# A hybrid decoder step: load order, a full tile of new value rows, strided head copies and moved small operations around the sample's softmax

**Trace summary.** How to read it: one execution, slowest core, us unless ns; L and a number is a source line. 1 busy time by engine, 2 the same in 40 slices (tenths; PEclk the granted TensorE clock), 3 DMA queues, 4 the chain that set the end, 5 groups by cost and what they waited for, 6 DMA issues and landing times.

```text
span 414.3 us, 8767 instructions; the slowest of 8 cores (409.6 to 414.3 us)
## 1 busy us (share of the span) xinstructions
PE 397.9 (96%) x3615; PEld 376.6 (91%) x3615; DVE 182.0 (44%) x565; ACT 138.1 (33%) x326; POOL 46.9 (11%) x85
## 2 busy tenths in 40 slices
PE   6998999999999999998999899899999999999986
PEld 6998999999999999776777658899999999999986
DVE  2583043032541111677882651376656556100174
ACT  3552856130030000455653324354333333211161
POOL 2330080030010002054211000000000000000000
PEclk9899999999999999996999999999999999999999
DMA  7948931325251229349999933999988888889401
GB/s 191 287 140 223 301 102 47 94 74 170 89 169 39 72 76 263 119 136 257 303 323 322 327 153 119 302 339 362 312 289 288 290 278 263 271 290 303 169 0 55
DMA packets 29319, 84.99 MB, mean 205 GB/s; under 512 B 4004, under 2 KB 11368, under 8 KB 27872
## 3 DMA queue, kind: packets, MB, share of 16 engines
q1 hardware_dynamic: 27552, 75.08, 57.1%
q0 software_dynamic: 1584, 9.34, 7.5%
q10 hardware_dynamic: 144, 0.02, 0.1%
HBM read 82.93 MB, written 1.49 MB: 204 GB/s over the span
## 4 chain that ended last, share of the span: by engine, by line
PE 84%; DMA 6%; DVE 5%; issue 1%; SPq 1%; ACT 1%; DVEq 0%; ACTq 0%
PE pp L980 34%; PE pp L612 27%; DMA x_in<-in_x_t 4%; PE pp L663 4%; PE pp L991 2%; PE pp L743 2%; PE pp L827 2%; PE pp L798 2%; PE pp L772 2%; PE pp L637 1%; DMA keep<-in_keep 1%; PE pp L844 1%; DVE probs L1503 1%; PE pp L807 1%; DMA w_raw<-in_w_kv 1%
## 5 line engine op out<-in xcount | busy, mean ns | idle before, releaser
L612 PE MATMUL pp<-x_hi,w_hi 128*128 128x344 f32 (+1 forms) x144 | 46.6, 324 | 0.0
L612 PE MATMUL pp<-x_hi,w_lo 128*128 128x344 f32 (+1 forms) x144 | 46.0, 319 | 0.0
L612 PE MATMUL pp<-x_lo,w_hi 128*128 128x344 f32 (+1 forms) x144 | 45.9, 319 | 0.0
L980 PE MATMUL pp<-xg,table 128*128 128x134 f32 x368 | 43.5, 277 | 0.0
L980 PEld LDWEIGHTS pp<-xg,table 128*128 128x128 f32 x368 | 42.8, 189 | 0.0
L612 PE MATMUL pp<-w_hi,x_lo 128*128 128x256 f32 (+1 forms) x136 | 38.3, 282 | 0.0
L612 PE MATMUL pp<-w_hi,x_hi 128*128 128x256 f32 (+1 forms) x136 | 38.2, 281 | 0.0
L612 PE MATMUL pp<-w_lo,x_hi 128*128 128x256 f32 (+1 forms) x136 | 38.2, 281 | 0.0
L1291 ACT ACTIVATE conv<-up,taps 128x134 f32<-128x134 f32 x44 | 21.7, 498 | 49.2 <-DVE up L1749 49.2
L1154 ACT ACTIVATE probs<-probs,neg_max 128x1024 f32<-128x1024 f32 (+1 forms) x16 | 15.0, 936 | 62.6 <-DVE neg_max L1503 62.6
L980 PE MATMUL pp<-xg,tw_l 128*128 128x134 f32 x288 | 34.0, 277 | 0.0
(11 more groups left out here) (278 smaller groups left out, 722.8 us busy)
## 6 DMA issues: line engine op xcount, KB each, us to landing
table<-in_w_up SPq DMA_DIRECT2D x22, 512.0 KB, 6.2
tw_l<-in_w_up SPq DMA_DIRECT2D x16, 512.0 KB, 6.5
w_raw<-in_w_kv SPq DMA_DIRECT2D x20, 256.0 KB, 5.8
x_in<-in_x_rows SPq DMA_DIRECT2D x8, 512.0 KB, 9.5
table<-forget_rows SPq DMA_DIRECT2D x8, 512.0 KB, 10.6
table<-in_w_down SPq DMA_DIRECT2D x8, 512.0 KB, 4.5
x_in<-in_x_t SPq DMA_DIRECT2D x6, 514.0 KB, 9.2
table<-in_w_out SPq DMA_DIRECT2D x6, 512.0 KB, 21.8
```

The costliest lines, as they stand in the source:

```text
L612: ins = nc.tensor.matmul(out, a[p], b[q], start=first and part == 0, stop=last and part == 2)
L980: last = nc.tensor.matmul(out, slot_of(i)[:, k, :], moving[:, k, :], start=(first and k == 0), stop=(last_part and k == kn - 1))
```

**Timings so far.**

| what | before |
|---|---|
| time, median of 3 runs | 416.77 us (415.95 to 418.73) |
| time of the profiled execution | 416.02 us |
| span of its slowest core (core 1) | 414.3 us, granted clock 0.988 |
| spans of the other cores | 409.6 to 413.6 us |
| TensorE busy, core 1 | 397.9 us (96%) |
| VectorE, ScalarE, GpSimd busy | 182.0, 138.1, 46.9 us |
| DMA share of core 1, 205 to 211 us | 1.03 |
| DMA share of core 1, 232 to 240 us | 1.02 |
| DMA share of core 1, 244 to 252 us | 0.01 |
| w_out tiles, from issue to landing (median) | 21.8 us |

**Task.**

```python
# group A: 8 forgetting heads over 4096 paged past tokens (4 kv heads) and the 4 new ones
s = concat([q @ k_past, q @ k_new]) * ATTN_SCALE + (c_new - c_key)   # c = cumsum(log f)
o_a = softmax(s)[..., :past] @ v_past + softmax(s)[..., past:] @ v_new
# group B: 8 dilated heads over a window buffer of 2048 and the 4 new ones,
# branches (window, dilation) = (128, 1), (512, 4), (2048, 16), merged by denominators
k_cat, v_cat = concat([cache_win_k, bk]), concat([cache_win_v, bv])
mix = concat([o_a, o_b])
x = x + rmsnorm(mix @ w_out, g_attn_post)      # then the ConvFFN and the gated embedding
```

**Change tried.** The load of v_win moves behind that of k_win. Only four w_out tiles are loaded ahead, and tiles 4 to 7 wait until the fourth gather of past values has landed. The four new value rows stand in a full tile of 128 rows, cleared at the start, so that they are weighed like the seven cached tiles. The eight copies of one head each into mix become two strided copies per group. row_max(1) moves behind the key copy of group 5 on VectorE, and factor(1) behind the one of group 5 on ScalarE.

```diff
-            sp.wait_ge(sem("biased"), UNITS - 4)
-            sp.dma_start(v_w[:, :, :], d["v_win"]).then_inc(sem("v_win_loaded"), 16)
...
             sp.dma_start(kw_t[:, :, :], d["k_win"]).then_inc(sem("k_win_loaded"), 16)
+            sp.dma_start(v_w[:, :, :], d["v_win"]).then_inc(sem("v_win_loaded"), 16)
             sp.wait_ge(sem("biased"), UNITS)
-            for i in range(8):
+            for i in range(4):
                 load_tile(i)
-            sp.wait_ge(sem("mixed_a"), HEADS)
-            sp.wait_ge(sem("mixed_b"), HEADS)
+            sp.wait_ge(sem("v_loaded"), 64)
+            for i in range(4, 8):
+                load_tile(i)
+            sp.wait_ge(sem("mixed_a"), 2)
+            sp.wait_ge(sem("mixed_b"), 2)
...
+            nc.gpsimd.memset(v_b[:, NT - 1, :], 0.0).then_inc(sem("halo_cleared"), 1)
...
             for t in range(2):
                 for c in range(4):
-                    if 2 * c + t < WIN_TILES:
-                        nc.tensor.matmul(pp[groups[c], 6, :], probs_b[:, t, groups[c]], v_w[:, 2 * c + t, :], start=(t == 0),
-                                         stop=(t == 1))
-            nc.tensor.matmul(pp[groups[3], 6, :], probs_b[:DEC_SEQ, 1, groups[3]], v_b[:DEC_SEQ, NT - 1, :],
-                             start=False, stop=True).then_inc(sem("b_weighed"), 1)
+                    rows = v_w[:, 2 * c + t, :] if 2 * c + t < WIN_TILES else v_b[:, NT - 1, :]
+                    last = nc.tensor.matmul(pp[groups[c], 6, :], probs_b[:, t, groups[c]], rows, start=(t == 0), stop=(t == 1))
+            last.then_inc(sem("b_weighed"), 1)
...
                                          accum_out=soft[:, 1, DENOM:DENOM + 1]).then_inc(sem("b_exped"), 1)
+                if g == 5:
                     factor(1)
...
-            for u in range(HEADS):
-                r0 = u % 2 * HEAD
-                c0 = u // 4 * 32 + u * DEC_SEQ
-                nc.scalar.copy(mix[r0:r0 + HEAD, u // 2, HALO + OWN:T], pp[r0:r0 + HEAD, 2, c0:c0 + DEC_SEQ])\
-                    .then_inc(sem("mixed_a"), 1)
+            for s in range(2):
+                blocks = pp[half(s), 2, 4 * s:4 * s + 96].rearrange("p (a c) -> p a c", c=48)[:, :, 0:16]
+                nc.scalar.copy(mix[half(s), 0:4, HALO + OWN:T].rearrange("p (a b) t -> p a b t", b=2),
+                               blocks.rearrange("p a (b e) -> p a b e", e=8)[:, :, :, 0:DEC_SEQ]).then_inc(sem("mixed_a"), 1)
...
             copy_keys(4)
-            row_max(1)
             for g in range(4, SLOTS // 4):
                 if g + 1 < SLOTS // 4:
                     copy_keys(g + 1)
                 if g == SLOTS // 8:
+                    row_max(1)
                     dve.wait_ge(sem("past_scored"), SLOTS // 8)
...
-            for u in range(HEADS):
-                r0 = u % 2 * HEAD
-                c0 = u // 2 * 32 + u * DEC_SEQ
-                nc.vector.tensor_copy(mix[r0:r0 + HEAD, 4 + u // 2, HALO + OWN:T], pp[r0:r0 + HEAD, 4, c0:c0 + DEC_SEQ])\
-                    .then_inc(sem("mixed_b"), 1)
+            for s in range(2):
+                blocks = pp[half(s), 4, 4 * s:4 * s + 160].rearrange("p (m c) -> p m c", c=40)
+                nc.vector.tensor_copy(mix[half(s), 4:, HALO + OWN:T], blocks[:, :, 0:DEC_SEQ]).then_inc(sem("mixed_b"), 1)
```

More of the change, by code:

```diff
@@ L596, in _ @@
             gather_values(3)
-            pool.wait_ge(sem("mixed_a"), HEADS)
-            pool.wait_ge(sem("mixed_b"), HEADS)
+            pool.wait_ge(sem("mixed_a"), 2)
+            pool.wait_ge(sem("mixed_b"), 2)
             pool.wait_ge(sem("tail_loaded"), 64)
@@ L1014, in mean_squares @@
                     .then_inc(sem("summed"), 1)
-            pe.wait_ge(sem("mixed_b"), HEADS)
+            pe.wait_ge(sem("mixed_b"), 2)
             out_half(0, 1)
@@ L1024, in _ @@
             out_half(1, 1)
-            pe.wait_ge(sem("mixed_a"), HEADS)
+            pe.wait_ge(sem("mixed_a"), 2)
             for m in range(KT):
@@ L1358, in sample_scaled @@
                 to = v_b[:DEC_SEQ, NT - 1, (c - 1) * V_COLS[c]:c * V_COLS[c]]
+                dve.wait_ge(sem("halo_cleared"), 3)
                 sample_values(c, to)
```

**Effect.** The edit saved 0.67% of the run time.

The changed kernel takes 413.69 us (median of 10 runs, lowest 412.96) against 418.34 us for the kernel before (median of 10 runs, lowest 415.25). The ratio is 0.9933, with a 95% interval of 0.9908 to 0.9957; it is worked out from runs in which neither die was slowed, so it is not the quotient of the two medians. That is 2.8 us less, with an interval of 1.8 to 3.8 us.

What follows compares the result with a forecast made beforehand. Between about 200 and 254 us TensorE was mostly taken as the limit, with short VectorE and ScalarE waits. On core 1, savings of 1.0, 0.5 and 0.3 us sum to 1.8 us; forecast 414.8 us, range 413.0 to 416.7.

Steps and rivals of the forecast that it cites:

- what TensorE gains in this stretch reaches the end: About 200 to 254 us, end of prompt attention and sample's softmax: gains reach the end through the weight matmuls after it.
- The head copies: ScalarE's eight small copies on the chain, 1.43 us, become two of some 0.4 us: 1.0 us goes; VectorE's eight give nothing.
- The window values: 14 matmuls (1.85 us) plus the four-row pair (0.97 us) become sixteen in 2.1 us: 0.7 us less, 0.5 counted.
- The moved row maxima: TensorE's 0.84 us wait for ScalarE's key copy goes; 1.5 us of VectorE operations before the next copy leave 0.3 us.
- the DMA order gives the slowest core nothing: Core 1, about 200 to 254 us: none of its waits there is on a load, so the order gains nothing.
- The forecast's risk on the slower side: Late w_out tiles, or VectorE's row maxima amid key copies, open a wait that also lowers the granted clock: 418 us.
- row maxima in the middle of the key copies lower the clock: Part of the slower-side case: VectorE's row maxima there open a wait lowering the granted clock; time rises to 418 us.
- core 4 would be faster than core 1: Core 4's waits, 1.2 us for window keys and 0.7 us for last gathered values, both go; it falls below core 1.

**Why the prediction was right.**

The time fell by 2.8 us (1.8 to 3.8 us) and came out at 413.69 us, inside the forecast range of 413.0 to 416.7 us, and by less than 1%, as forecast. The forecast was 414.8 us, 2.0 us below the 416.77 us known then; its three terms add up to 1.8 us, and it names nothing for the other 0.2 us.

The main cause is in two parts. Three edits of the engines' programs take 1.92 us of TensorE's path on every core. The DMA order (the window's values loaded behind its keys, and four w_out tiles behind the last gather of past values) takes away waits that differ from core to core, for the window keys and for that gather. Alone, the edits brought 1.0 us (433.15 us) and the order 1.4 us (432.92 us), both against 433.55 us. Together they brought 2.7 us.

The nearness of 2.0 and 2.8 us is in part luck. The forecast held that what TensorE gains in this stretch reaches the end, and priced the DMA order at nothing. With the old order the 1.92 us of the three edits brought only 1.0 us (0.2 to 1.8 us), so the one depended on the other.

The head copies: forecast 1.0 us, measured 0.78 us (the stretch fell from 4.14 to 3.36 us). The two strided copies take 0.36 us instead of 1.43 us, so the price of a copy was right. But part of the old eight had run while TensorE still had matmuls to do, and only what stood behind those could be won. In the kernel before TensorE stood still for only 0.5 us of those 1.43 us (its waits on core 1: total, times, longest):

```profile
PE pp L1001 <- ACT mix L1246: 0.5, 1, 0.5
```

The window values, with the four new rows in a full tile: forecast 0.7 us less matmul time, of which 0.5 us counted. Measured were 0.97 us less in the weighing and 0.40 us more behind it, since TensorE then comes early to group B's scaled output, which VectorE delivers; the net is 0.57 us. The forecast priced sixteen matmuls at sixteen fourteenths of fourteen. They took 1.86 us, as long as fourteen had. They run in four partition groups, the fourth group had one fewer, and the added ones fill its empty place. The pair over four rows had stood at that same place, in the same group behind the same matmuls, and still cost its full 0.97 us. So its shape of four rows kept it from running beside the others; why, no run shows.

The moved row maxima: forecast that 0.84 us of waiting goes and all but 0.3 us comes back later. Measured were 0.88 us gone and 0.31 us back, net 0.57 us. With only these two operations put back, the two stretches returned to 7.07 and 2.98 us. VectorE's 1.5 us of small operations do stand before the next key copies, ScalarE's too, which comes behind a wait of 2.40 us for them. But TensorE has a group's scores and the turn of group B's probabilities to do in that time, and loses only 0.31 us.

The sum of the three was forecast at 1.8 us and measured at 1.92 us. The stretches of the head copies and of the window values have their new lengths in all four profiles with the edits, whatever the DMA order, and their old ones in all four without; neither edit was tried by itself.

The step that failed is that the DMA order gives the slowest core nothing, since none of its waits is on a load. The order is worth 1.4 us by itself, with an interval of 0.4 to 2.3 us. The step read one core of one profile. But which core is the slowest changes from execution to execution (in the ten of the changed kernel it was one of seven), and the waits for loads strike some cores and not others. In the profile before, core 4 was only 0.7 us faster than core 1, and its 0.7 us wait for the gather cost more than itself. Two stretches of core 4 (PE, PEld, DVE, ACT, POOL busy, granted clock, DMA share, GB/s):

```profile
240.00:245.00 5.00, 4.30 (x42) 2.69 (x44) 2.69 (x13) 0.59 (x1) 0.00 (x0) 0.75 0.37 145
245.00:250.00 5.00, 5.00 (x60) 2.84 (x52) 0.81 (x3) 0.00 (x0) 0.00 (x0) 0.91 0.00 0
```

Behind the wait the granted clock fell, to 0.50 from 242.5 to 245 us, and core 4 weighed the past values in 6.28 us instead of 4.58. The forecast counted the wait and not the clock. On another chip, with all eight w_out tiles ahead, cores waited up to 1.9 us and then weighed at a granted clock of 0.50 (1.2 GHz) in 8.64 us.

Core 1 itself had stops of 0.79 and 0.61 us that the profile calls "issue", at fixed places in rows of equal matmuls, and I had passed over them because they named no tile. In the changed kernel it has none there: its stretch up to the window scores fell from 7.88 to 6.94 us and the window scores from 2.54 to 1.93 us. That the order took them away is not shown, as is said below.

The two moves are not equal. Moving v_win behind k_win alone changed nothing (434.13 against 433.55 us, ratio 1.0013, 0.9984 to 1.0042), although TensorE was 1.0 us quicker to the window scores: six of eight cores then waited for the gather. Letting four w_out tiles wait for the gather, alone, brought 1.0 us (ratio 0.9976, 0.9951 to 1.0000). These intervals overlap, so it is the traces that tell the moves apart: with all eight tiles ahead 13 of 24 cores waited for the gather, with four late none of 40. The late tiles are what lets the other savings through.

The forecast's risk on the slower side, that the late tiles open a wait, did not occur. On core 1 they were issued from 240.9 us on, landed in a median of 5.8 us instead of 21.8 us, and TensorE never waited for one. That row maxima in the middle of the key copies lower the clock did not occur either. That core 4 would be faster than core 1 was right, 405.4 against 413.5 us, but it already had been, 413.6 against 414.3 us.

What stays open is whether the order shortens the "issue" stops. Summed from 200 to 262 us and divided by eight cores, stops and waits for the window keys came to 1.7 and 1.6 us in the two kernels that had both loads in the old order, and to 0.3, 0.6, 1.3 and 1.4 us in the four profiles with the new one. But most of that difference can be the waits for keys, which five of 24 cores had with v_win first (up to 2.2 us) and none of 40 with k_win first. The stops alone came to 1.4 and 1.1 us with the old order, inside the scatter of the new one. The traces do tie a stop to TensorE's instructions, as 89 stops in eight profiles ended 0.9 to 1.6 us after the end of a 16 KB instruction packet. That data in the queues delays these packets is argued, and no run tested it alone.

**What to carry to other kernels.**

When the DMA engines are full, ask of each prefetch what it stands in front of: tiles that are first read over ten microseconds later were ahead of a gather that was needed at once, and letting them wait for it cost nothing, as the engines were idle afterwards. A saving upstream of a late load only lengthens the wait for it, so test both together and look at all cores, since such a wait strikes some cores and not others. Do not pass over "issue" stops at a fixed place of the program: compare them with the times of the instruction packets. And where matmuls run in partition groups, as here, price one that fills an empty group at nothing and one over few rows at its full length.

**What the runs showed of the hardware.**

Waits of 1.2 and 1.9 us for a DMA, on cores that had been busy at a granted clock of 1.00, were followed by a granted clock of 0.50, and the 4.58 us of matmuls behind them took 8.64 us. Behind waits of 0.6, 0.7 and 0.9 us they took 6.22, 6.28 and 6.22 us. It does not follow each time: three cores waited 0.6, 1.3 and 1.5 us and weighed in 4.6 us. Two cores weighed in 6.22 us at a lower clock with no such wait.

Stops of TensorE between equal matmuls, 89 in eight profiles and 0.2 to 2.3 us long, ended 0.9 to 1.6 us after the end of a 16 KB packet of its instruction queue.

Two matmuls over four rows held TensorE for 0.97 us where four matmuls over 128 rows in four partition groups took about 0.46 us (1.86 us for sixteen).

Two strided ScalarE copies of 64x16 took 0.36 us together, where eight copies of 64x4 with the same elements took 1.43 us.
